# First mixer: the last eight modulation blocks summed over chunks on VectorE, ScalarE and GpSimd

## What was changed

Blocks 4 to 11 no longer go through TensorE as eight chunk products each. For the odd blocks VectorE scales each chunk by the token vector's entries and adds them up over the eight chunks; for the even ones ScalarE scales the chunks in place and GpSimd adds them up. Each sum (128 x 512) lies in `ACC`, in the place of the ring's last slot (`LAST_SLOT`), whose first load now waits for the last row sum. TensorE then sums the 128 rows of each of the eight sums with a column of ones (`PICK`), four blocks in the step `("sums", 0)` behind `hy` 3 and four in `("sums", 1)` behind `hy` 6. The PSUM bank for blocks 4 to 11 is held from the first of these steps to the second, instead of from block 4 to block 11. The order of all other steps and the slots of the ring stay as they are. Left out below are lines that only enter the new steps in each engine's table of steps.

```diff
@@ -123,7 +123,7 @@
 
 
 AFTER = {("hy", 0): ("sp", 1), ("b", 1, 1): ("v", 1, 1), ("o", 0): ("hy", 3), ("o", 1): ("cv", 0), ("osum",): ("hy", 6), ("ob", 0): ("ic", 0, 3),
-         ("mod", 1): ("ic", 0, 3), ("sp", 0): ("ada", 9), ("sp", 1): ("ada", 10)}
+         ("sums", 0): ("hy", 3), ("sums", 1): ("hy", 6), ("mod", 1): ("ic", 0, 3), ("sp", 0): ("ada", 9), ("sp", 1): ("ada", 10)}
 for _d in range(2):
     AFTER["st", _d, 1], AFTER["st", _d, 0], AFTER["qk", _d] = ("v", 1, 1), ("v", 0, 1), ("q", 1)
 
@@ -174,7 +174,8 @@
 
 
 GLA_OUT = [("o", 0), ("o", 1), ("osum",), ("ob", 0), ("ob", 1)]
-LATE = [("ada", b) for b in range(4, 12)] + [("mod", 1)]
+BY_DVE, BY_ACT = (5, 7, 9, 11), (4, 6, 8, 10)
+LATE = [("ada", b) for b in range(4, 12)] + [("sums", 0), ("sums", 1), ("mod", 1)]
 MIX1 = SETUP + GLA_IN + merged((REST + FILTERS + CONV, 1), (gla_direction(0), 1), (gla_direction(1) + GLA_OUT, 0.8), (LATE, 0.16)) \
     + [("wr",), ("out", 0), ("out", 1), ("rows", 0), ("out", 2), ("rows", 1), ("out", 3), ("rows", 2), ("rows", 3)]
 
@@ -472,6 +473,9 @@
         DEC = take(2, 2, 4)
         EQ, EK = [T[:, 0:2, :], take(2, 256)], [T[:, 2:4, :], take(2, 256)]
         E1, K1, KT = [[take(2, 256), CH[:, 2 * x:2 * x + 2, :]] for x in range(3)]
+        PICK = take(46)
+        assert mem.top <= COLS - SLOT
+        ACC = V(COLS - SLOT, 8, 512)
         aF = T[:, 2:4, :]
         SCR = [M[:, 4 * d:4 * d + 4, :].rearrange("p (e h) (t c) -> p e h t c", e=2, c=128) for d in range(2)]
         OS, OQ = CH[:, 0:4, :], CH[:, 4:8, :]
@@ -736,8 +740,10 @@
                 n = int(blk > 3)
                 first, last = ((0, 3), (4, 11))[n]
                 w, i = weights("ada", blk)
+                if blk in BY_DVE + BY_ACT:
+                    return
                 wv = w.rearrange("p (k n) -> p k n", k=8)
-                if blk == first:
+                if blk == 0:
                     fresh("ada", n, hold=True)
                 c = 14 - 2 * (blk - first)
                 g.wait_ge(*at("scp"))
@@ -745,11 +751,25 @@
                 for kk in range(2):
                     for q in range(4):
                         ins = g.matmul(bank("ada", n)[32 * q:32 * q + 32, :], SCP[:, 2 * q + kk, c:c + 32], wv[:, 2 * q + kk, :],
-                                       start=blk == first and kk == 0, stop=blk == last and kk == 1, skip_group_check=True)
+                                       start=blk == 0 and kk == 0, stop=blk == last and kk == 1, skip_group_check=True)
                 ins.then_inc(*(full("ada", n) if blk == last else up("pe")))
                 finished(i)
                 if blk == last:
                     banks.release("ada", n)
+
+            def sums(h):
+
+                if h == 0:
+                    fresh("ada", 1, hold=True)
+                    g.wait_ge(*at("pick"))
+                for b in range(4 * h + 4, 4 * h + 8):
+                    g.wait_ge(*at("acc", b))
+                    q, c = b % 4, 14 - 2 * (b - 4)
+                    ins = g.matmul(bank("ada", 1)[32 * q:32 * q + 32, :], PICK[:, c:c + 32], ACC[:, b - 4, :], start=h == 0, stop=h == 1,
+                                   skip_group_check=True)
+                ins.then_inc(*(full("ada", 1) if h else up("pe")))
+                if h:
+                    banks.release("ada", 1)
 
             def mod(n):
 
@@ -1794,6 +1814,9 @@
             v.memset(EPS5, 1e-5).then_inc(*out("eps"))
             v.memset(ONES, 1.0).then_inc(*out("ones"))
             v.memset(SCP, 0.0).then_inc(*out("scp0"))
+            v.memset(PICK, 0.0).then_inc(*out())
+            settle()
+            v.memset(PICK[:, 14:15], 1.0).then_inc(*out("pick"))
 
             def w1():
                 v.wait_ge(*at("p1"))
@@ -1829,6 +1852,20 @@
                 v.tensor_tensor(SPEC[:, o, 0, :, :], PS[:, b0:b0 + 2, :], XO, ALU.add).then_inc(*out())
                 v.tensor_tensor(SPEC[:, o, 1, :, :], PS[:, b0:b0 + 2, :], XO, ALU.subtract).then_inc(*out("sp", o, 0))
                 note("dve", "sp", o, 1)
+
+            def ada(blk):
+                if blk not in BY_DVE:
+                    return
+                i = order.index((("ada", blk), SLOT))
+                w, acc = RING[SLOTS[i]].rearrange("p (k n) -> p k n", k=8), ACC[:, blk - 4, :]
+                v.wait_ge(*at("scp"))
+                v.wait_ge(*at("landed", i))
+                v.tensor_scalar(acc, w[:, 0, :], SCP[:, 0, 14:15], None, ALU.mult).then_inc(*out())
+                for k in range(1, 8):
+                    settle()
+                    v.scalar_tensor_tensor(out=acc, in0=w[:, k, :], scalar=SCP[:, k, 14:15], in1=acc, op0=ALU.mult, op1=ALU.add) \
+                        .then_inc(*(out("acc", blk) if k == 7 else out()))
+                note("dve", "read", i)
 
             def mod(n):
                 m0, m1 = ((0, 16), (16, 48))[n]
@@ -2810,9 +2847,20 @@
                 odd_times("cv", o)
 
             def ada(blk):
-                if blk not in (3, 11):
-                    return
-                n = int(blk > 3)
+                if blk == 3:
+                    row(0)
+                elif blk in BY_ACT:
+                    i = order.index((("ada", blk), SLOT))
+                    w = RING[SLOTS[i]].rearrange("p (k n) -> p k n", k=8)
+                    s.wait_ge(*at("landed", i))
+                    for k in range(8):
+                        s.activation(w[:, k, :], w[:, k, :], ACT.Copy, bias=0.0, scale=SCP[:, k, 14:15]).then_inc(*out("scaled", blk, k))
+
+            def sums(h):
+                if h:
+                    row(1)
+
+            def row(n):
                 full("ada", n)
                 s.activation(ROW, bank("ada", n), ACT.Copy).then_inc(*out("ada", n))
 
@@ -3279,6 +3327,20 @@
                 s.wait_ge(*at("xr", l, 31))
 
 
+        def pool(p):
+
+            sig.stage = "mix"
+            for blk in BY_ACT:
+                i = order.index((("ada", blk), SLOT))
+                w, acc = RING[SLOTS[i]].rearrange("p (k n) -> p k n", k=8), ACC[:, blk - 4, :]
+                p.wait_ge(*at("scaled", blk, 1))
+                p.tensor_tensor(acc, w[:, 0, :], w[:, 1, :], ALU.add).then_inc(*up("pool"))
+                for k in range(2, 8):
+                    p.wait_ge(*at("scaled", blk, k))
+                    p.wait_ge(*now("pool"))
+                    p.tensor_tensor(acc, acc, w[:, k, :], ALU.add).then_inc(*(up("pool", "acc", blk) if k == 7 else up("pool")))
+                note("pool", "read", i)
+
         def sync(q):
             sig.stage = "sync"
             flagged = {}
@@ -3359,6 +3421,8 @@
                     q.wait_ge(*at("full", "o", 1))
                 if SLOTS[i] == HID_SLOT:
                     q.wait_ge(*at("ma", 1))
+                if i == SLOTS.index(LAST_SLOT):
+                    q.wait_ge(*at("full", "ada", 1))
                 if SLOTS[i] == HM_SLOT:
                     for last in (("v", 0, 1), ("q", 1), ("g", 3), ("hy", 11)):
                         q.wait_ge(*at("full", *last))
```

More of the change, by code:

```diff
@@ L1006, in tensor @@
             sig.stage = "mix"
-            steps = dict(w1=w1, w2=w2, ht=ht, sp=sp, ada=ada, mod=mod, xsum=xsum, csum=csum, hy=hy, ut=ut, cv=cv, ic=ic,
+            steps = dict(w1=w1, w2=w2, ht=ht, sp=sp, ada=ada, sums=sums, mod=mod, xsum=xsum, csum=csum, hy=hy, ut=ut, cv=cv, ic=ic,
                          q=q, k=k, v=v, g=gate, a=a_, gates=gates, b=b, kt=kt, st=st, scr=scr, o=o_, osum=osum, ob=ob, wr=wr, out=out_, rows=rows)
@@ L2025, in rows @@
                 ins.then_inc(*out("bn1", b))
-            steps = dict(w1=w1, w2=w2, hz=hz_, ht=ht, sp=sp, mod=mod, xsq=xsq, xs=xs, hm=modulate, csq=csq, cs=cs, hy=hy, cv=cv, ic=ic,
+            steps = dict(w1=w1, w2=w2, hz=hz_, ht=ht, sp=sp, ada=ada, mod=mod, xsq=xsq, xs=xs, hm=modulate, csq=csq, cs=cs, hy=hy, cv=cv, ic=ic,
                          a=a_, gates=gates, b=b, st=st, qk=qk, scr=scr, osum=osum, ob=ob, wr=wr, out=out_, rows=rows)
@@ L2933, in rows @@
                 s.activation(HT[:, :, b * 256:(b + 1) * 256], bank("htt", b).rearrange("p (t c) -> p t c", t=2), ACT.Copy).then_inc(*out("htt", b))
-            steps = dict(w2=lambda: sine(0), hz=lambda: sine(1), sp=sp, ada=ada, xsq=xsq, xsum=xsum, hm=modulate, csq=csq, csum=csum,
+            steps = dict(w2=lambda: sine(0), hz=lambda: sine(1), sp=sp, ada=ada, sums=sums, xsq=xsq, xsum=xsum, hm=modulate, csq=csq, csum=csum,
                          hy=hy, ut=ut, cv=cv, q=q, k=k, v=vv, g=gate, gates=gates, b=b, kt=kt, qk=qk, o=o_, osum=osum, rows=rows)
@@ L3414, in overflow_sync @@
                 q.wait_ge(*at("full", "xd", l, 31, 7))
-        for engine in (tensor, vector, scalar, sync):
+        for engine in (tensor, vector, scalar, pool, sync):
             engine(Counted())
@@ L3436, in _ @@
             scalar(s)
+        @block.gpsimd
+        def _(p):
+            sig.start()
+            pool(p)
         @block.sync
```

## What the kernel has to compute

```python
mod_x = jnp.split((jax.nn.silu(c) @ w_ada[l] + b_ada[l])[:, None, :], N_MOD, axis=-1)
mod_c = jnp.split((jax.nn.silu(c_ctx) @ w_ada[l] + b_ada[l])[None, None, :], N_MOD, axis=-1)
gla_c, g_c, hy_c = project(ctx, mod_c)      # uses mod_c[0], mod_c[1]
gla_x, g_x, hy_x = project(x, mod_x)        # uses mod_x[0], mod_x[1]
x = x + mod_x[2] * merge(o_x, g_x, hy_x)
x = x + channel_mix(x, mod_x)               # uses mod_x[3], mod_x[4], mod_x[5]
return _rmsnorm(x, norm_final_g)
```

## Baseline

| | |
|---|---|
| median of 3 runs | 1540.24 us (1536.66 to 1545.33) |
| the profiled execution: time, span | 1536.73 us, 1534.9 us |
| TensorE busy | 1289.7 us (84%) |
| VectorE, ScalarE, GpSimd busy | 480.8 us (31%), 296.0 us (19%), 0.2 us |
| chain that ended last | TensorE 65%, DMA 28%, VectorE 5% |
| read from HBM | 490.39 MB |

### Its profile

The page is one execution under the profiler, slowest core; times in us unless marked ns, Lnnn a source line. Parts: engine busy times, 40 slices in busy tenths (PEclk is TensorE's granted clock), DMA queues, the critical chain, the costliest instruction groups (busy, mean ns, idle before and its releaser), DMA issues.

```text
span 1534.9 us, 18806 instructions
## 1 busy us (share of the span) xinstructions
PE 1289.7 (84%) x7664; PEld 733.9 (48%) x7664; DVE 480.8 (31%) x1156; ACT 296.0 (19%) x616; POOL 0.2 (0%) x4
## 2 busy tenths in 40 slices
PE   6999999966665655679999999965999999999568
PEld 4565788422221211147868744421478687443214
DVE  5225473101010200013676442210237754322102
ACT  2422211100000000021322322200123333122002
POOL 0000000000000000000000000000000000000000
PEclk9999999978787788889999999986999999999779
DMA  9476279999999999997414579999945135999995
GB/s 402 176 261 233 110 297 415 376 427 426 428 428 428 427 427 430 427 427 319 171 49 165 215 321 372 402 425 418 421 194 219 41 125 220 362 373 422 422 419 221
DMA packets 44286, 492.77 MB, mean 321 GB/s; under 512 B 4896, under 2 KB 5280, under 8 KB 13088
## 3 DMA queue, kind: packets, MB, share of 16 engines
q1 hardware_dynamic: 44048, 491.32, 77.8%
q10 hardware_dynamic: 144, 0.13, 0.0%
HBM read 490.39 MB, written 1.05 MB: 320 GB/s over the span
## 4 chain that ended last, share of the span: by engine, by line
PE 65%; DMA 28%; DVE 5%; issue 1%; ACT 1%; SPq 0%; DVEq 0%
PE PS L675 21%; DMA A<-ring_d 20%; DMA A<-ranked_d 7%; PE PS L1602 7%; PE PS L1035 4%; PE PS L1629 4%; PE PS L1446 4%; PE PS L1585 4%; PE PS L680 3%; PE PS L1567 2%; PE PS L1670 2%; PE PS L980 2%; PE PS L1383 1%; PE PS L747 1%; PE PS L1656 1%
## 5 line engine op out<-in xcount | busy, mean ns | idle before, releaser
L675 PE MATMUL PS<-A 128*128 128x256 f32 (+4 forms) x1552 | 362.1, 390 | 4.4 <-DVE A L2092 1.0
L1035 PE MATMUL PS<-A 128*32 128x512 f32 x1472 | 221.6, 738 | 132.7 <-DMA A<-ring_d 132.3
L675 PEld LDWEIGHTS PS<-A 128*128 128x128 f32 x1552 | 271.6, 193 | 86.7 <-issue 52.1
L1035 PEld LDWEIGHTS PS<-A 128*32 128x32 f32 x1472 | 49.6, 122 | 293.8 <-issue 231.7
L1602 PE MATMUL PS<-A 128*32 128x512 f32 (+1 forms) x768 | 111.9, 667 | 67.3 <-DMA A<-ranked_d 66.6
L2157 DVE TENSOR_TENSOR A<-A,PS 128x512 f32<-128x512 f32 x8 | 5.5, 688 | 317.9 <-PE PS L1035 317.9
L1602 PEld LDWEIGHTS PS<-A 128*32 128x32 f32 (+1 forms) x768 | 32.3, 126 | 136.8 <-issue 135.9
L1629 PE MATMUL PS<-A 128*32 128x512 f32 (+1 forms) x512 | 80.3, 596 | 1.5 <-issue 1.4
L2661 DVE TENSOR_TENSOR A<-A,PS 128x256 f32<-128x256 f32 x22 | 9.3, 421 | 220.0 <-ACT A L3216 220.0
L680 PE MATMUL PS<-A 128*128 128x128 f32 (+1 forms) x396 | 59.0, 280 | 10.8 <-DVE A L2157 7.1
L680 PEld LDWEIGHTS PS<-A 128*128 128x128 f32 (+1 forms) x396 | 45.7, 145 | 46.0 <-issue 26.5
(11 more groups left out here) (396 smaller groups left out, 1284.9 us busy)
## 6 DMA issues: line engine op xcount, KB each, us to landing
A<-ring_d SPq DMA_DIRECT2D x151, 2048.0 KB, 26.0
A<-ranked_d SPq DMA_DIRECT2D x44, 2048.0 KB, 14.4
A<-ranked_d SPq DMA_DIRECT2D x40, 1024.0 KB, 22.5
A<-ranked_d SPq DMA_DIRECT2D x16, 512.0 KB, 20.5
A<-ranked_d SPq DMA_DIRECT2D x8, 768.0 KB, 18.4
A<-ring_d SPq DMA_DIRECT2D x8, 512.0 KB, 10.3
A<-ring_d SPq DMA_DIRECT2D x5, 768.0 KB, 9.9
A<-ring_d SPq DMA_DIRECT2D x2, 1312.0 KB, 28.7
```

What stands on the lines that cost most here:

```text
L675: ins = g.matmul(out, l, r, start=n == 0, stop=n == len(pairs) - 1)
L1035: ins = g.matmul(ps[32 * e:32 * e + 32, :], rows_of(kk, e), wv[4 * (kk % 2) + e], start=kk == 0, stop=kk == 7)
```

## Timing with the edit

The edit cost 0.91% of the run time.

| | before | after |
|---|---|---|
| median | 1538.95 us (4 runs, 1536.66 to 1545.33) | 1555.31 us (4 runs, 1550.69 to 1557.0) |
| the profiled execution: time, span | 1536.73 us, 1534.9 us | 1550.69 us, 1548.6 us |
| TensorE, VectorE, ScalarE, GpSimd busy | 1289.7, 480.8, 296.0, 0.2 us | 1285.6, 505.9, 315.2, 37.4 us |

The ratio is 1.0091, with a 95% interval of 1.0066 to 1.0116: the change makes the kernel slower by about 0.9%, 14 us.

What follows compares the result with a forecast made beforehand. TensorE was taken as the limit where the change acts; a 13.5 us gross gain is eaten by the slot chain, and with VectorE's lateness and the sums the stage ends about 3 us later: 1543 us, 1533 to 1556 in 8 of 10.

Steps and rivals of the forecast that it cites:

- The direction: First mixer: the gain is eaten and the stage ends about 3 us later; slower by over 0.5% had chance 0.35.
- gross gain of 13.5 us: TensorE in the first mixer: eight modulation blocks, 14.8 us, taken away; row sums of some 1.3 us come back.
- The slot chain: Blocks 4 to 7 share one ring slot, held some 10 us instead of 1.9; gate-step transposes come near 123 us.
- What VectorE was late with afterwards: Blocks 9 and 11 put 5.5 us each ahead of VectorE's filter and convolution-input work, seen some 2 us late.
- The clock: TensorE runs almost without a gap at the full clock up to about 280 us; no loss was counted for it.
- The other side: GpSimd adds in 0.9 us, slack hides the lumps, two thirds of the gain stays: 1531 us; faster by over 0.5%: 0.15.

## Afterwards

### Why the prediction was in range and its likeliest time too low

**The direction.** It was forecast that a gross gain of 13.5 us would be eaten, and a little more. That held: TensorE lost eight blocks of 1.85 us, 14.8 us, and gained two steps of row sums of 1.0 us each (1.3 us were forecast for both). The size did not hold: 1543 us was named as likeliest, 3 us of loss, and the loss was 14 us by the ratio. 1555.3 us lies inside 1533 to 1556, at its very end, and with runs from 1550.7 to 1557.0 that it fell inside is luck. What came, slower by over 0.5%, had a chance of 0.35; within 0.5% had 0.50.

**The slot chain: right in mechanism, short in size.** The forecast had each block of the shared ring slot held about 10 us by ScalarE and GpSimd, blocks 5, 6 and 7 landing near 85, 98 and 115 us, VectorE at block 7 until 121 and TensorE's transposes at 123. Measured: a hold of 11.7 us for block 4 (67.3 to 79.0) and 11.2 for block 6, passes or scaling of the three blocks beginning at 86.8, 100.6 and 119.8, VectorE there until 125.7, transposes at 127.9. GpSimd's adds took 1.28 us, as estimated, but start 1.41 us apart, and a block's passes took 5.9 us instead of 5.5. Over three loads, two holds and two lumps of passes it added up to 5 us. The pause of 5.0 us behind block 5's passes was not forecast; it lies off the path that sets the transposes' time, as the chain that ended last has no TensorE work from 67 to 128 us.

**What VectorE was late with afterwards: mis-sized.** The forecast had VectorE done with the first convolution inputs 2 us later than before. It was done 10.8 us later (176.1 us instead of 165.3), and TensorE reached the transposes behind them at 176.2 instead of 167.6. The chain's 5 us are part of that. Behind it VectorE was the path itself: from 119.8 to 150.4 us it was idle for 2.5 us, so each lump of passes pushed all that followed, and TensorE waited 3.6, 1.75 and 1.15 us for it, where it had waited 1.3 in all before.

**The clock: no term of the sum.** TensorE's clock had been at 1.00 through the stage, and the forecast kept it there. Behind the new pauses of 5.0, 6.3 and 3.6 us the granted clock was 0.85 (96 to 105 us), 0.79 (120 to 136) and 0.81 (144 to 160), 1.2 GHz for part of each. The same matmuls took 8.80 for 7.13, 1.09 for 0.60, 6.49 for 4.56 and 10.07 for 7.34 us: 6.8 us together. The Trainium skill, page "TensorE: Matmul & The Clock Gate", Part 1, says that a gate sets the array's clock to half or full rate by how busy it has lately been; the rows agree. Not every pause costs that: with one add instead of seven the last of these groups took 7.10 us, where it had taken 10.07, at full clock and behind a pause of 3.56.

**The account** from the start of that stage (near 64 us) to the first convolution's transposes: 14.8 us saved, 17.4 us of pauses more (18.7 against 1.3), 6.8 us of lower clock, 9.2 us lost (the three give 9.4). The row sums add 2.0, and the router's first matmuls ran 1.5 us slower, which makes 12.7; since the stage began 0.5 us earlier than before, 12.2 us stood at the first DMA wait of the chain that ended last. The router's 1.5 us came and went with the execution (it was absent with one add and there with only three blocks moved), so they can't be laid to the change. From the DMA wait to the end the profiled execution lost 1.5 us more, and the medians say 14 to 16 in all: where that rest goes was not settled.

**The main cause** is the hold of a shared ring slot by its slow readers, with VectorE waiting in program order for the next block ahead of work that TensorE needs. With GpSimd's adds cut to one, that stretch took 104.6 us instead of 112.6 (103.4 before the change). With all seven adds run but the slot given back after the first, it took 104.5: the hold, not GpSimd's being busy, makes most of that stretch's loss. The kernel took 1547.1 us then, in one run, beside 1540.0 for the one before: at the first DMA wait 1.1 us of that stood from the stretch, 2.0 from the row sums and 3.2 from matmuls behind them at the lower clock. VectorE's passes are the other link. Cut to one of eight, with the adds whole, they left the kernel at 1540.2 us, 15 us less than with the change and no better than before it; with only three blocks moved, all to VectorE, and none to GpSimd, it took 1540.6. So the hold taken out undoes most of the stretch's loss and the passes taken out undo all of it (99.2 us), but at the end neither is ahead of the kernel before: with one add TensorE's pauses still came to 14.8 us, the whole saving. Moving block 7 behind the gate step in VectorE's order removed the 6.25 us pause, but only 1.4 us of that was left at the convolution's transposes (1551.4 us for the kernel): VectorE had no slack behind it, and the lower clock took 3 us. What wasn't tried is a slot of its own for each block, with the sums as they are, or the adds kept and ScalarE's scaling (5 us of each hold) taken out.

**The other side**, adds in 0.9 us and two thirds of the gain kept, did not occur; adds took 1.28 us, and even with one add the stretch was 1.2 us longer than before.

### What to carry to other kernels

Work taken off the engine that sets the pace is only won if what replaces it gives its input buffer back as fast: ask first which load waits for the new reader, and who stands in program order behind that load. A lump of work on an engine with idle time is free where its data have landed and the idle time lies behind it, not ahead: with three blocks moved TensorE waited for neither of the first two lumps, and 2.5 us at the third, which stood in front of busy work. Where one queue loads the blocks in a fixed order, a held slot also holds the loads queued behind it. Allow for the clock at each new pause of TensorE: behind three pauses of 3.6 to 6.3 us the slower matmuls cost 1.7 to 2.7 us more here, behind one of 3.56 nothing.

### What the runs showed of the hardware

While GpSimd adds, VectorE's operations with two SBUF inputs take longer. The gate step of 128x512, 0.69 us before, took 1.48 us in the changed kernel, and an operation on one partition 2.32 instead of 1.21 us (timeline of VectorE):

```profile
73.27 1.48 DVE L1978 TENSOR_TENSOR A<-A 128x512 f32<-128x512 f32 x1 [5.27 <-ACT A L2932]
...
135.78 2.32 DVE L1845 TENSOR_TENSOR A<-A 1x1024 f32<-1x1024 f32 x1
...
144.07 6.36 DVE L1866 SCALAR_TENSOR_TENSOR A<-A 128x512 f32<-128x512 f32 x7
```

Seven passes took 6.36 us beside GpSimd's last add and 5.47 without. Together that is some 3 us in the changed kernel. All its operations with two SBUF inputs that met an add were slower, by 0.3 to 1.1 us; those with one input from PSUM were not. The adds took longer too: six in 8.9 and 9.4 us where they met such operations, 8.3 where they did not, so half a microsecond of block 4's hold comes from this. The Trainium skill, page "SBUF — State Buffer", section "SBUF: two separate sides", says that VectorE with two SBUF inputs and GpSimd share a port pair that one instruction holds to its end; the rows agree, and each loss in the changed kernel was less than one add. One operation with a single SBUF input was hit as well, in the kernel with one pass of eight: 1.57 us beside an add, 0.48 elsewhere. It mattered little for the end: in the run with seven adds and an early release seven passes took up to 7.45 us, 2 us more than without adds, and the stretch was as short as with one add.
